# A decoder layer on one core: sample attention moved between the attention pairs, and the gate projections moved behind both

**Trace summary.** The page is one execution under the profiler, slowest core; times in us unless marked ns, Lnnn a source line. Parts: engine busy times, 40 slices in busy tenths (PEclk is TensorE's granted clock), DMA queues, the critical chain, the costliest instruction groups (busy, mean ns, idle before and its releaser), DMA issues.

```text
span 1023.6 us, 22630 instructions
## 1 busy us (share of the span) xinstructions
PE 968.4 (95%) x9310; PEld 902.2 (88%) x9310; DVE 665.7 (65%) x1054; ACT 385.6 (38%) x857; POOL 69.1 (7%) x76
## 2 busy tenths in 40 slices
PE   4999999999999999688899999999999999999995
PEld 3899999978889898565679999999999999999995
DVE  7467556765555555988836668697773335777567
ACT  4224332325151514333333413566651124565331
POOL 0000000000000011766200000000000000000000
PEclk9899999999999999799999999999999999999998
DMA  9504444313132335999553834224233332332643
GB/s 257 169 24 106 123 121 111 88 21 105 43 104 72 103 99 181 358 391 358 222 197 111 257 102 131 75 65 124 82 92 90 91 102 78 109 97 65 182 119 123
DMA packets 179381, 136.89 MB, mean 134 GB/s; under 512 B 19219, under 2 KB 163448, under 8 KB 179032
## 3 DMA queue, kind: packets, MB, share of 16 engines
q1 hardware_dynamic: 166442, 93.47, 32.7%
q0 software_dynamic: 10368, 37.75, 9.9%
q10 hardware_dynamic: 2502, 4.68, 1.3%
HBM read 124.17 MB, written 11.80 MB: 133 GB/s over the span
## 4 chain that ended last, share of the span: by engine, by line
PE 77%; DVE 12%; issue 5%; ACT 3%; DMA 2%; ACTq 0%; DVEq 0%; POOL 0%; SPq 0%; POOLq 0%
PE PS L1990 33%; PE PS L2218 8%; PE PS L2667 8%; PE PS L2729 5%; PE PS L2001 3%; PE PS L2562 3%; DVE w_lo L1202 3%; PE PS L2445 3%; PE PS L2390 2%; PE PS L2255 1%; ACT p_sample L949 1%; PE PS L2244 1%; PE PS L2232 1%; PE PS L2316 1%; DVE pages_T L1461 1%
## 5 line engine op out<-in xcount | busy, mean ns | idle before, releaser
L1990 PE MATMUL PS<-x_hi,w_hi 128*128 128x262 f32 (+1 forms) x744 | 164.0, 292 | 2.8 <-DVE x_lo L1249 1.4
L1202 DVE TENSOR_TENSOR w_lo<-w_raw,w_hi 128x2048 fp32r<-128x2048 f32 (+3 forms) x65 | 125.9, 1936 | 61.1 <-ACT w_hi L680 49.6
L1990 PE MATMUL PS<-x_lo,w_hi 128*128 128x262 f32 (+1 forms) x744 | 159.9, 287 | 0.0
L1990 PE MATMUL PS<-x_hi,w_lo 128*128 128x262 f32 (+1 forms) x744 | 159.6, 286 | 0.0
L680 ACT ACTIVATE w_hi<-w_raw 128x2048 fp32r<-128x2048 f32 (+3 forms) x59 | 94.5, 1602 | 147.3 <-PE PS L1990 88.5
L1990 PEld LDWEIGHTS PS<-x_hi,w_hi 128*128 128x128 f32 x744 | 120.7, 190 | 6.0 <-issue 2.4
L1990 PEld LDWEIGHTS PS<-x_lo,w_hi 128*128 128x128 f32 x744 | 120.1, 190 | 0.0
L1990 PEld LDWEIGHTS PS<-x_hi,w_lo 128*128 128x128 f32 x744 | 119.9, 190 | 0.0
L2218 PE MATMUL PS<-x_hi,w_hi 128*128 128x262 f32 (+1 forms) x256 | 78.7, 307 | 0.0
L631 POOL DMA_INDIRECT pages_c<-in_cache_kv_latent_dram,page_rows x48 | 46.4, 966 | 404.9 <-DVE w_uk_T L1508 374.5
L2218 PE MATMUL PS<-x_hi,w_lo 128*128 128x262 f32 (+1 forms) x256 | 73.5, 287 | 0.0
(11 more groups left out here) (380 smaller groups left out, 2294.2 us busy)
## 6 DMA issues: line engine op xcount, KB each, us to landing
w_raw<-in_w_ffn_in_dram SPq DMA_DIRECT2D x44, 512.0 KB, 4.9
w_raw<-in_w_in_dram SPq DMA_DIRECT2D x37, 512.0 KB, 6.9
w_raw<-in_w_ffn_out_dram SPq DMA_DIRECT2D x28, 320.0 KB, 3.9
w_raw<-in_w_o_dram SPq DMA_DIRECT2D x12, 512.0 KB, 5.7
w_raw<-in_w_ffn_out_dram SPq DMA_DIRECT2D x16, 384.0 KB, 4.0
gate_scratch<-gate_out ACTq DMA_DIRECT2D x8, 524.0 KB, 3.4
gates<-gate_scratch SPq DMA_DIRECT2D x8, 524.0 KB, 9.3
x_T_scratch<-x_sum_T SPq DMA_DIRECT2D x1, 2144.0 KB, 7.5
```

Of the source, the lines that this page charges most:

```text
L1202: V.tensor_tensor(WL[:, par, 0:nk], RAW[:, par, 0:nk], WH[:, par, 0:nk].bitcast(F32), ALU.subtract).then_inc(s_wsplit, 1)
L1990: last = T.matmul(PS[:, bank, 0:n], w[:, par, k, m * P:(m + 1) * P], x[:, k0 + k, half * n:(half + 1) * n], start=start and k == 0 and w i ...
```

**Starting point.**

- median of three runs: 1023.96 us
- the profiled execution's own time: 1025.43 us
- its span in the profile: 1023.6 us
- PE busy: 968.4 us (95%), 9310 matmuls
- DVE busy: 665.7 us (65%)
- ACT busy: 385.6 us (38%)
- GpSimd busy: 69.1 us (7%)
- the chain that ended last: PE 77%, DVE 12%, issue 5%, ACT 3%, DMA 2%

**Task.**

```python
h = x @ w_in                      # q latent, c latent, rope key, retention q k v gate, gates ga gb
# prompt, 8 heads, 528 positions, causal
s = einsum('bqhn,bkhn->bhqk', qn, k_nope) + einsum('bqhr,bkr->bhqk', qr, k_rope)
p = softmax(where(causal, s * scale, -inf))
o = einsum('bhqk,bkhv->bqhv', p, v)
# sample, 8 requests, 8 heads, 32 pages of 128 rows each, in the latent space
q_abs = einsum('bthn,chn->bthc', q_nope, w_uk)
s_past = einsum('bthc,bsc->bhts', q_abs, c_past) + einsum('bthr,bsr->bhts', q_rope, kr_past)
p = softmax(concat([s_past, s_new]) * scale)
o = (p @ [c_past, c_new]) @ w_uv
# merge
m = sigmoid(ga) * (attn_o @ w_attn_out) + sigmoid(gb) * (ret_o @ w_ret_out)
x = LN1(alpha * x + m @ w_o)
x = LN2(alpha * x + ConvFFN(x))
```

**Patch.** The loop over the four pairs no longer holds gates. Each sample is cut into 10 units, and `units` says which of the 80 units stand at which point of a pair: 15 in the first pair, 20 in each of the others, the last five behind them. All three engines follow the same list. Preparing the samples' queries for all heads moves ahead of the pairs, the page chunks get 18 homes, partly in the weight buffers, and the gathers start behind the last retention head. In a pair, DVE finds the maxima and inverts the row sums, and ACT multiplies the exponentials by the inverse; ACT also takes the copies of queries, keys, values and outputs that DVE did. Behind the samples each gate slot (two tiles of 8 k) is followed by its merge slot (two tiles of 4 k); the gates stay in SBUF, and the activations for them are read back from DRAM and split again.

```diff
+        def units(p, at_):
+
+            if p == 0:
+                n, before = (0, 0, 1, 1, 1, 1, 2, 1, 2, 1, 2, 2, 1), 0
+            else:
+                n, before = (1, 2, 3, 1, 1, 2, 1, 2, 1, 2, 1, 2, 1), 15 + 20 * (p - 1)
+            before += sum(n[:at_])
+            return range(before, before + n[at_])
+
+        UNITS = 10
+        AFTER_PAIRS = range(75, UNITS * DEC)
...
+            def gather(b, c):
+                g = b * NCH + c
+                if g >= NH_PG:
+                    pool.wait_ge(S["pv_chunk"], g - NH_PG + 1)
+                if g >= 11:
+                    pool.sem_inc(S["go_on"])
+                    pool.wait_ge(S["page_turned"], g - 10)
+                chunk(b, c)
+
+            pool.wait_ge(S["head_done"], RH)
+            for c in range(2, NCH):
+                gather(0, c)
+            pool.wait_ge(s_done, N_MIX)
+            for c in range(2):
+                gather(0, c)
+            pool.wait_ge(S["lat_normed"], 2)
             rope_page(0)
             for b in range(1, DEC):
                 for c in range(NCH):
...
+            def normalise(s):
+                t, hh = divmod(s, 2)
+                act.wait_ge(inverted.sem, inverted.after())
+                r, w = tile_cols(t)[1], score_width(t)
+                at_ = 16 * hh
+                nc.scalar.activation(EX[0:r, hh, 0:w], EX[0:r, hh, 0:w], ACT.Copy, scale=SMX[0:r, at_ + 7:at_ + 8]
+                                     ).then_inc(S["probs_ready"], 1)
 
             def probs_back(s):
 
...
+            def sample_act(j):
+
+                b, u = divmod(j, UNITS)
+                if u == 0 and b:
+                    exp_sample((b - 1) % 2, 0)
+                if u == 1 and b:
+                    exp_sample((b - 1) % 2, 1)
+                if u == 3 and b + 1 < DEC:
                     stage_query(b + 1)
-                if b == DEC - 1:
-                    ret_hi()
-                parts_back(1)
-                if b:
+                if u == 4:
+                    parts_back()
+                if b == DEC - 1 and 5 <= u < 9:
+                    x_again_hi(u - 5)
+                if u == 9 and b:
                     outputs_back(b - 1)
 
-            spread_query()
...
+                normalise(0)
+                normalise(1)
+                for j in units(p, 2):
+                    sample_act(j)
+                for s in range(2 * NT):
+                    now = units(p, 3 + s)
+                    probs_back(s)
+                    for j in now[:1]:
+                        sample_act(j)
+                    if s + 2 < 2 * NT:
+                        exps(s + 2)
+                    for j in now[1:]:
+                        sample_act(j)
+                    if s + 2 < 2 * NT:
+                        normalise(s + 2)
+                act.wait_ge(S["at_full"], p + 1)
+                nc.scalar.activation(AT[:, p, DEC:T0], PS[:, 3, DEC:T0], ACT.Copy)
+                nc.scalar.activation(AT[:, p, T0:], PS[:, 2, :], ACT.Copy).then_inc(S["pair_copied"], 1)
+                if p == 0:
...
-            def normalise(s):
+            def invert_sums(s):
                 t, hh = divmod(s, 2)
                 dve.wait_ge(expd.sem, expd.after())
                 r, w = tile_cols(t)[1], score_width(t)
                 at_ = 16 * hh
-                V.reciprocal(SMX[0:r, at_ + 7:at_ + 8], SMX[0:r, at_ + 4:at_ + 5]).then_inc(chain.sem, 1)
-                dve.wait_ge(chain.sem, chain.after())
-                V.tensor_scalar(EX[0:r, hh, 0:w], EX[0:r, hh, 0:w], SMX[0:r, at_ + 7:at_ + 8], None, ALU.mult
-                                ).then_inc(S["probs_ready"], 1)
-
...
+            def sample_dve(j):
+
+                b, u = divmod(j, UNITS)
                 par, more = b % 2, b + 1 < DEC
-                if more:
+                if u == 0:
+                    turn_chunk(b, 7)
+                if u == 6 and b >= 2:
+                    latent_out(par, b - 2)
+                if u == 5 and b:
+                    inv_sum(1 - par)
+                if u == 7:
+                    scores_back(par, b)
+                if u == 9:
+                    max_rows(par)
+                if more and 2 <= u < 6:
+                    turn_chunk(b + 1, u - 2)
+                if more and u == 6:
+                    turn_rope(b + 1)
+                if more and u >= 7:
+                    turn_chunk(b + 1, u - 3)
+                if not more and 5 <= u < 9:
+                    x_again_lo(u - 5)
+
...
+                for s in range(2 * NT):
+                    now = units(p, 3 + s)
+                    for j in now[:1]:
+                        sample_dve(j)
+                    if s + 2 < 2 * NT:
+                        maxima(s + 2)
+                    for j in now[1:]:
+                        sample_dve(j)
+                    if s + 2 < 2 * NT:
+                        invert_sums(s + 2)
...
+            def sample_unit(j):
+
+                b, u = divmod(j, UNITS)
+                par = b % 2
+                if u == 0:
+                    pe.wait_ge(q_staged.sem, q_staged.after())
+                    if b >= 2:
+                        pe.wait_ge(o_parts.sem, o_parts.after())
+                    score_half(b, 0, range(5))
+                if u == 1:
+                    score_half(b, 0, range(5, 9))
+                if u == 2:
+                    score_half(b, 1, range(5))
+                if u == 3:
+                    score_half(b, 1, range(5, 9))
+                if u == 4:
+                    if b:
+                        sum_spread(1 - par)
+                    pe.wait_ge(parts.sem, parts.after())
+                    if b:
+                        weigh_chunk(b - 1, 0)
...
+            def attn_pair(p):
...
+                pe.wait_ge(S["pair_copied"], 5 * p + 2)
+                project_values(p)
+                if p == 0:
+                    spread_query()
+                for j in units(p, 1):
+                    sample_unit(j)
+                pe.wait_ge(S["pair_copied"], 5 * p + 4)
+                scores(0)
+                scores(1)
+                for j in units(p, 2):
+                    sample_unit(j)
+                for s in range(2 * NT):
+                    now = units(p, 3 + s)
+                    turn_probs(s)
+                    for j in now[:1]:
+                        sample_unit(j)
+                    pe.wait_ge(probs_back.sem, probs_back.after())
+                    if s + 2 < 2 * NT:
+                        scores(s + 2)
+                    if s % 2:
+                        last = weigh(s // 2)
+                    for j in now[1:]:
+                        sample_unit(j)
...
+            for p in range(4):
+                attn_pair(p)
+            for j in AFTER_PAIRS:
+                sample_unit(j)
...
+            for q in range(2):
+                pe.wait_ge(S["x2_split"], q + 1)
+                gate_tile(N_MIX, 0, range(2 * q, 2 * q + 2))
+            for q in range(2, 4):
+                pe.wait_ge(S["x2_split"], q + 1)
+                gate_tile(N_MIX, 0, range(2 * q, 2 * q + 2))
+            sum_spread(1)
+            pe.wait_ge(o_parts.sem, o_parts.after())
+            for c in range(4):
...
+            for n in range(N_MIX, N_O, 2):
+                if n > N_MIX:
+                    for m in range(2):
+                        gate_tile(n, m)
                 for m in range(2):
-                    merge_tile(n, m)
```

More of the change, by code:

```diff
@@ L268, in build @@
[L268 to L271, removed]
+        (QN, MR, TQ, UQ, UK), e2 = plan(
+            0, ("q_lat", [P, 3, COLS]), ("mla_rope", [P, COLS]), ("rope_tmp", [P, 2, COLS]), ("w_uq", [P, 3, 2, P]),
+            ("w_uk", [P, 2, P]))
@@ L354, in build @@
             sem(n)
[L355 to L359, removed]
+        s_pg = [sem(f"pages_landed{j}") for j in range(NH_PG)]
         S = sems
@@ L545, in _ @@
[L545 to L552, removed]
@@ new lines, in _ @@
+            out_stored.add(7)
+            sp.wait_ge(S["v_full"], 4)
+            sp.wait_ge(S["q_taken"], 8)
+            sp.dma_start(XT[:], xT_scr).then_inc(S["y_back"], 16)
+            for jj in range(4):
+                for i, (off, w_m) in enumerate(((OFF_GB, w_ro), (OFF_GA, w_ao))):
+                    n = N_MIX + 4 * jj + 2 * i
+                    c0 = 2 * jj * P
+                    if n == N_MIX:
+                        sp.wait_ge(S["pv_chunk"], 48)
+                    cols_slot(n, w_in, off + c0, off + c0 + P)
+                    if n == N_MIX:
+                        sp.wait_ge(S["pv_chunk"], 54)
+                    cols_slot(n + 1, w_m, c0, c0 + P, 4)
@@ new lines, in attn_pair @@
+            def attn_pair(p):
+                for j in units(p, 0):
+                    sample_act(j)
+                for hh in range(2):
+                    act.wait_ge(q_full.sem, q_full.after())
+                    nc.scalar.activation(two(QT[0:64, hh, :]), pair(2 + hh, 0, 64), ACT.Copy).then_inc(S["pair_copied"], 1)
```

(243 more changed lines are left out.)

760 lines of the change are left out of this document (246 added, 514 removed).

**Predicted.** PE and DVE, both nearly full and in lockstep, bound the mixed stage: 8 us preparation, 190 us mixed and 141 us gates and merge make 339 us against 355 us before, 16 us less. Predicted 1008 us, range 984 to 1034 us.

**Outcome.** The edit cost 13.7% of the run time.

The changed kernel takes 1165.33 us (1161.92 to 1169.0, eight runs), the kernel before 1024.69 us in the same comparison (1020.99 to 1026.91, eight runs). The ratio is 1.1373, 95% interval 1.135 to 1.1396: slower by about 140 us, where 16 us less was forecast. The profiled execution took 1160.86 us; its span is 1159.0 us.

What follows compares the result with a forecast made beforehand.

Steps and rivals of the forecast that it cites:

- 16 us less: End of latents to end of merge: 339 us after against 355 us before, everything behind unchanged; chance of faster 0.70.
- the cost of the gates: 768 gate matmuls, about 23 us a pair and 94 us in all, move behind the samples at the same cost.
- a pair without gates leaves 25 us of PE: In the four pairs: a pair of about 49 us without its gates leaves some 25 us of PE, four 100 us.
- a sample needs 7.4 us: PE per sample: two scoring runs of 1.97 us, one weighing run of 1.77, 1.7 for turning; eight 60 us.
- PE and DVE each need about 160 us: Mixed stage of pairs and samples: 160 us of PE, about 158 us of DVE, whose sample work is mostly page transposes.
- coupling stretches to 190 us: Mixed stage: two engines that full, all three in order and in lockstep, give 190 us, not 160.
- 198 us to the preparation and the four mixed pairs: After the latents: 8 us to prepare the sample queries, then 190 us for the mixed stage.
- 141 us to the rest: Behind the mixed stage: gates about 94 us, and 384 merge matmuls about 47 us at the same rate.
- its stretch before was 355 us: Kernel before, from the end of the latents (205 us) to the end of the merge (about 560 us).
- the run of 30 matmuls in 1.77 us: The one weighing run of 1.77 us counted in each sample's 7.4 us of PE.
- The named way to the other side: Softmax round trips DVE, ACT, DVE, ACT, PE with units put in: pair 54 us, mixed stage 216, kernel 1034; slower 0.23.

**Why the prediction was wrong.**

The forecast was 1008 us, as a sum: the cost of the gates moves unchanged behind the samples, a pair without gates leaves 25 us of PE, a sample needs 7.4 us, and PE and DVE each need about 160 us for four pairs and eight samples, which coupling stretches to 190 us. The kernel took 1165.33 us instead of 1024.69 us, and the range ended at 1034 us.

**The main cause: pages are gathered too late, because 18 homes are too few for the new order.** A gather must wait until the old chunk in its home has been weighed, and three of a sample's eight chunks are transposed in the same one of the ten units as that weighing, or in the next. From the gather's issue to landing it takes 4.2 to 8.0 us, and DVE, which works in order, stood 111 us in such waits with the maxima and inverses of the pairs behind it; page transfers were 75 us of the chain that ended last, and three mixed pairs lasted 263.8 us. With chunks 5 to 7 of each sample taken from the first sample, so that the homes reach three samples back (the deep ring, in what follows) and 21 of the 64 page gathers are left out, those waits vanished, the three pairs lasted 178.2 us, and the kernel took 1078.47 us: 87 of the 140 us. With all pages gathered into the same 18 homes and only the transposes put later, it took 1098.27 us, so 67 us come back without a byte less. The step that failed is the unspoken one, that DMA with room to spare means pages in time: the sum has no term for a wait for a page. The DMA share was about 0.36 in these pairs, and what counted was when a gather was allowed to start. The Trainium skill, "DMA: Bandwidth & Descriptors", Anatomy of one DMA, states that DMA engines do not wait on semaphores and that the wait is on the issuing sequencer. The trace agrees, with GpSimd 14.26 us idle in front of one gather until PE had weighed. The Trainium skill, "Perfetto Trace Analysis", Optimization Strategy, holds that the same gap repeating on the engine that should be saturated can mean too few buffers. The trace agrees: the gap repeated 22 times on DVE.

**The rest: a pair without gates does not leave 25 us.** That was busy time subtracted from busy time. With the deep ring and all sample units behind the pairs, a bare pair took 55.6 us on average (166.9 us for three), while the old pair with 23 us of gate matmuls in it took 48.7 us. Each of its ten steps is a round trip through PE, DVE, ACT and back, and the gates had filled the gaps of that trip. With nothing to fill them PE was granted a clock of 0.59 to 0.62 on average in those pairs, against 1.00 before. How much of the 55.6 us is the lower clock and how much the round trip was not separated by a run. An estimate from the traces: the ten steps of the second bare pair hold 22 us of PE on the chain that ended last, and its widest scores took 2.07 us, against 1.12 us for the same scores at a clock of 1.00 in a mixed pair with the deep ring. At that ratio the 22 us would be 12 us at the full clock, and the bare pair about 45 us: still far from 25 us, and only some 4 us under the old pair with all its gates.

**Where the samples' gain went.** The samples do hide in part: they took 107.8 us by themselves behind bare pairs, and two of them made a pair only 3.8 us longer (59.4 against 55.6 us). Some of that is the clock, which was 0.91 to 0.94 with them in the pair; against the 45 us estimated above they cost about 14 us. A pair has one gap to fill, and the gates had filled it. From the end of the latents at 205 us to the start of w_o, the kernel before took 373.3 us and the one with the deep ring 421.4 us, 48 us more. Of that, the preparation and the first pair gave +23.4 (57.3 to 80.7), the three other pairs +32.5 (145.7 to 178.2), the samples behind the pairs and the change to the gates -98.2 (110.0 to 11.8), and the stretch of gates and merges +90.4 (60.3 to 150.7; the 768 gate matmuls alone are 94 us at 0.122 us). The forecast gave 198 us to the preparation and the four mixed pairs, which took 258.9 us even with the deep ring, and 141 us to the rest, which took 162.5 us.

**Two readings of the trace were wrong as well.** The forecast took w_o before to start at 560 us, so that its stretch before was 355 us. But the run of matmuls that it read was cut off at 560 us, where the view ended. Whole, it is

```profile
535.27 32.54 PE PS L1990 x264
...
578.25 3.98 PE PS L2562 x30
```

and w_o starts at 578.25 us; the stretch is 373 us, and the same sum would have given 34 us less, still further from the outcome. And the run of 30 matmuls in 1.77 us that stood for a sample's weighing is less than half of it: a sample's eight chunks are 64 such matmuls, which at the same rate makes 9.4 us of PE for a sample and not 7.4, or 16 us more for eight.

**What held.** The gates and merges kept their price: 0.122 us for a matmul in the dense run, and 150.7 us with the deep ring, in which the last sample's weighing stands too, against 141 us forecast. The named way to the other side was a softmax round trip, with the units put into it, that stretches a pair to 54 us. It had the path right and, without the waits for pages, nearly the size (59.4 us), but not the reason: a bare pair with no unit in it already took 55.6 us, and scaling on ACT, which it counted as one of the trip's changes of engine, cost no time that shows. It gave the waits for pages no price, and they brought the pair to 87.9 us.

**The place of the scaling has no share.** With the scaling of the exponentials back on DVE the kernel took 1164.33 us, and with the deep ring 1080.4 us against 1078.47 us. The copies of queries, keys, values and outputs, which also went from DVE to ACT, were not put back in any run.

What was settled by runs is the share of the waits for pages and of the scaling. The division of the remaining 50 us into terms is read from two traces and not each isolated by a run; no run put the gates back into the pairs beside the samples.

**What to carry to other kernels.**

A ring of buffers is judged by order, not by bandwidth: for each buffer, count the steps from the last use that frees it to the first use of what is loaded next, and compare them with the load's time from issue to landing. Work that stands in the gaps of a chain of small steps can cost little there and its full price elsewhere, so before it is moved out, the time of the bare chain has to be known; busy time minus busy time does not give it.

**What the runs showed of the hardware.**

In the bare pairs, where PE worked in short bursts with 16 us of gaps in 55 us, the granted clock fell to its lower level, 1.2 GHz (0.50 in the rows), in whole stretches, here in the first pair and in the second of the three bare pairs after it:

```profile
250.00:275.00 25.00, 15.21 (x51) 7.48 (x50) 5.28 (x17) 9.87 (x30) 0.00 (x0) 0.50 0.00 0
...
375.00:400.00 25.00, 17.56 (x69) 9.84 (x71) 4.42 (x12) 8.76 (x22) 0.00 (x0) 0.50 0.00 0
```

The score matmul of 96x512 took 1140 ns on average there, 734 ns in the mixed pairs with the deep ring, and 591 ns in the old pairs, where gates kept PE busy (one row from each trace, in this order):

```profile
L2236 PE MATMUL PS<-k_heads,q_heads 96*128 96x512 f32 x16 | 16.6, 1140 | 13.3 <-ACT probs_T L861 13.3
...
L2236 PE MATMUL PS<-k_heads,q_heads 96*128 96x512 f32 x16 | 10.4, 734 | 4.9 <-ACT probs_T L861 4.8
...
L2229 PE MATMUL PS<-k_heads,q_heads 96*128 96x512 f32 x16 | 8.2, 591 | 0.0
```

The Trainium skill, "TensorE: Matmul & The Clock Gate", Part 1, describes these two levels and ties them to how busy PE has recently been. The rows agree: 0.50 in these stretches, and 1.00 in the old pairs, where PE was busy for all of 48.70 us. So thinning out PE's work in this chain of waits cost time on PE as well, and the gates there had kept its clock up.
